# A gated scan in both directions: one score step per level instead of one per level and direction

**Profile.** One profiled execution on the slowest core, in us unless ns is written; L12 is line 12 of the kernel. 1 busy time (PEld: TensorE's weight loads), 2 busy tenths in 40 slices (PEclk: granted clock), 3 DMA queues, 4 the chain that ended last, 5 costly groups with the idle time before them and its releaser, 6 DMA issues.

```text
span 949.1 us, 10498 instructions
## 1 busy us (share of the span) xinstructions
PE 819.6 (86%) x3946; PEld 447.9 (47%) x3946; DVE 317.5 (33%) x656; ACT 154.8 (16%) x269; POOL 69.8 (7%) x64
## 2 busy tenths in 40 slices
PE   1699969988899999799999899899799897939882
PEld 0388448544455444675535445453454352505340
DVE  2120586666654427622222212212121121202116
ACT  1212342111112311211111101111111010101111
POOL 0000123344320000300000000000000000000000
PEclk9889979999999999899999989999899898969997
DMA  8962422556565277668699999999999999899901
GB/s 289 385 211 98 168 89 89 189 189 233 189 242 204 87 264 287 245 238 352 240 423 422 420 422 420 421 422 420 421 422 421 421 421 417 365 421 422 366 1 44
DMA packets 68001, 279.98 MB, mean 295 GB/s; under 512 B 8912, under 2 KB 10960, under 8 KB 43120
## 3 DMA queue, kind: packets, MB, share of 16 engines
q1 hardware_dynamic: 63888, 270.56, 71.6%
q0 software_dynamic: 2144, 5.84, 1.8%
q10 hardware_dynamic: 1920, 2.92, 0.9%
HBM read 277.69 MB, written 1.61 MB: 294 GB/s over the span
## 4 chain that ended last, share of the span: by engine, by line
PE 69%; DMA 13%; DVE 8%; issue 3%; ACT 2%; SPq 2%; POOL 2%; PEldq 0%; DVEq 0%; PEld 0%; ACTq 0%
PE bank L1694 23%; DMA up_homes<-in_w_exp_up 9%; PE bank L1720 9%; PE bank L1450 7%; PE bank L1678 5%; PE bank L1731 5%; PE bank L1457 4%; PE bank L1592 3%; PE bank L1576 3%; DMA up_homes<-in_w_ada 2%; DVE lev_e L1079 2%; PE bank L1430 2%; PE bank L1473 2%; PE bank L1602 1%; POOL lev_k L682 1%
## 5 line engine op out<-in xcount | busy, mean ns | idle before, releaser
L1694 PE MATMUL bank<-up_homes,x_g 128*64 128x512 f32 (+2 forms) x1024 | 217.5, 647 | 41.3 <-DMA up_homes<-in_w_exp_up 40.1
L1694 PEld LDWEIGHTS bank<-up_homes,x_g 128*64 128x64 f32 (+2 forms) x1024 | 72.1, 140 | 166.1 <-issue 164.4
L1457 PE MATMUL bank<-up_homes,down_homes 128*128 128x512 f32 x256 | 112.9, 594 | 2.0 <-issue 2.0
L1720 PE MATMUL bank<-down_homes,hid_t 128*32 128x512 f32 (+2 forms) x424 | 95.6, 599 | 0.7 <-ACT hid_t L912 0.7
L1324 DVE SCALAR_TENSOR_TENSOR hid<-silu_g,slot_gate,bank 128x256 f32<-128x256 f32 x29 | 13.9, 480 | 206.8 <-ACT silu_g L902 206.8
L1334 DVE TENSOR_TENSOR y_lo<-bank,y_hi 128x512 fp32r<-128x512 f32 x58 | 37.6, 687 | 119.7 <-ACT y_hi L897 119.7
L1457 PEld LDWEIGHTS bank<-up_homes,down_homes 128*128 128x128 f32 x256 | 47.4, 190 | 61.7 <-issue 61.7
L1450 PE MATMUL bank<-down_homes,up_homes 128*128 128x256 f32 x288 | 65.9, 390 | 2.3 <-DVE down_homes L1010 1.8
L1450 PEld LDWEIGHTS bank<-down_homes,up_homes 128*128 128x128 f32 x288 | 56.0, 196 | 11.3 <-issue 3.4
L682 POOL TENSOR_TENSOR lev_k<-up_homes,lev_e 128x512 f32<-128x512 f32 x28 | 47.6, 1700 | 179.7 <-ACT lev_e L828 175.7
L1678 PE MATMUL bank<-pick,h_hi 128*128 128x256 f32 x240 | 51.7, 297 | 0.0
(11 more groups left out here) (241 smaller groups left out, 793.6 us busy)
## 6 DMA issues: line engine op xcount, KB each, us to landing
up_homes<-in_w_exp_gate SPq DMA_DIRECT2D x64, 1024.0 KB, 15.0
up_homes<-in_w_exp_up SPq DMA_DIRECT2D x64, 1024.0 KB, 17.2
down_homes<-in_w_exp_down SPq DMA_DIRECT2D x53, 1024.0 KB, 17.3
up_homes<-in_w_in SPq DMA_DIRECT2D x13, 2048.0 KB, 9.1
up_homes<-in_w_ada SPq DMA_DIRECT2D x12, 2048.0 KB, 9.4
down_extra<-in_w_exp_down SPq DMA_DIRECT2D x11, 1024.0 KB, 16.4
up_homes<-in_w_out SPq DMA_DIRECT2D x2, 2048.0 KB, 10.9
up_homes<-mod_dram POOLq DMA_DIRECT2D x4, 512.0 KB, 7.1
```

What stands on the lines that cost most here:

```text
L1457: ins = mm(out[:, :], h_t[:, k, tok(h)], w[:, k, :], start=k == 0, stop=k == KD - 1)
L1694: ins = mm(gu_bank[i * m:(i + 1) * m, :].rearrange("p (b n) -> p b n", b=2), x_g[:, k, st * QUAD + i * m:st * QUAD + (i + 1) * m], w[i][:, k],
L1720: ins = mm(y_bank[h][i * m:(i + 1) * m, :], hid_t[:, f, i * m:(i + 1) * m], w[i][:, f * D + h * BANK:f * D + (h + 1) * BANK], start=f == 0 ...
```

**Timings so far.**

- median of 3 runs: 949.46 us (948.23 to 949.88)
- the profiled execution, its own time: 951.25 us
- its span, first to last instruction: 949.1 us
- PE busy: 819.6 us (86% of the span)
- DVE / ACT / POOL busy: 317.5 / 154.8 / 69.8 us
- HBM read: 277.69 MB

**Computes.**

```
f     = lb + (1 - lb) * sigmoid(z);  log_f = log(max(f, F_MIN));  k = (1 - lb) * sigmoid(-z)
b     = cumsum(log_f)                                   # along the tokens of the direction
score[t, s] = sum_d q[t, d] * exp(b[t, d] - b[s, d]) * k[s, d]      for s at or before t
o     = score @ v + (q * exp(b)) @ S0                   # forward + backward, then RMS norm, gate
```

**Change tried.** The forward and the backward step of one group and level become one step. Their masks don't overlap, and at one level the forward keys lie in the half that holds the backward queries, so one `lev_k` (forward keys in the early halves, backward keys in the late ones) and one `lev_q` (the reverse) hold both, and the same four products give both directions' scores. There are 14 level steps and the two diagonal ones. A step now has four differences of 256 columns on DVE (keys into `lev_e`, queries into `lev_eq`, which lies in `tmp`), two exponentials of 512 columns on ACT, two key products of 256 columns on POOL (each over every second run of `LEVELS[n]` columns), one query product on DVE, four products on PE and one masked copy. Steps begin with product (5,0) in place of (4,0), two with the first product of a chunk and one with the second; they end at (10,0), and the stages begin at (10,1). There are 8 masks in place of 15. Besides, the constants that order the first two experts last by load now put expert 0 behind expert 1 always.

```diff
-N_MASK = 2 * len(LEVELS) + 1
+N_MASK = len(LEVELS) + 1
-    put("tie", -(np.arange(N_EXP) / N_EXP + 2.0 * TOK * (np.arange(N_EXP) < FIXED))[None].repeat(P, 0))
-    put("own_tie", -(i / N_EXP + 2.0 * TOK * (i < FIXED))[:, None])
+    fixed_last = 2.0 * TOK * np.maximum(FIXED - i, 0)
+    put("tie", -(i / N_EXP + fixed_last)[None, :N_EXP].repeat(P, 0))
+    put("own_tie", -(i / N_EXP + fixed_last)[:, None])
...
-STEPS = [(d, g, n) for d in range(2) for g in range(G) for n in range(len(LEVELS))] + \
-        [(None, g, None) for g in range(G)]
+STEPS = [(g, n) for g in range(G) for n in range(len(LEVELS))] + [(g, None) for g in range(G)]
...
-STEP_FROM = PRODUCT_NO[("in", 4, 0)]
+STEP_FROM = PRODUCT_NO[("in", 5, 0)]
+STEPS_PER_PRODUCT = [2, 1]
...
-            between = [("step", s) for s in left[:2]]
-            left = left[2:]
+            n_now = STEPS_PER_PRODUCT[turn % len(STEPS_PER_PRODUCT)]
+            turn += 1
+            between = [("step", s) for s in left[:n_now]]
+            left = left[n_now:]
...
+        lev_eq = tmp[:, :, :].rearrange("p h t -> p (h t)").rearrange("p (a h t) -> p a h t", a=2, h=HEADS)
...
-                        nc.gpsimd.tensor_tensor(lev_k[:, at % 2], kgate[:, d, :, tok(g)], lev_e[:, at % 2],
-                                                ALU.mult).then_inc(k_ready, 1)
+                        for d in range(2):
+                            own = lambda t: t.rearrange("p h (m a i) -> p h m a i", a=2, i=LEVELS[n])[:, :, :, d, :]
+                            nc.gpsimd.tensor_tensor(own(lev_k[:, at % 2]), own(kgate[:, d, :, tok(g)]), own(lev_e[:, at % 2]),
+                                                    ALU.mult).then_inc(k_ready, 1)
...
                         nc.scalar.activation(lev_e[:, at % 2], lev_e[:, at % 2], ACT.Exp).then_inc(exp_ready, 1)
+                        nc.scalar.activation(lev_eq[:, at % 2], lev_eq[:, at % 2], ACT.Exp).then_inc(query_exp_ready, 1)
...
-                nc.vector.tensor_tensor(e[:, :, :, below, :], mid, b[:, :, :, below, :], ALU.subtract)
-                nc.vector.tensor_tensor(e[:, :, :, above, :], b[:, :, :, above, :], mid, ALU.subtract).then_inc(diff_ready, 1)
+                    dve.wait_ge(k_ready, 2 * (s - 1))
+                for d in range(2):
+                    b = halves(fgate[:, d, :, tok(g)])
+                    at = b[:, :, :, 0, half - 1:half] if d == 0 else b[:, :, :, 1, 0:1]
+                    mid = at.broadcast_to([P, HEADS, P // (2 * half), half])
+                    key, query = d, 1 - d
+                    nc.vector.tensor_tensor(e_k[:, :, :, key, :], mid, b[:, :, :, key, :], ALU.subtract)
+                    ins = nc.vector.tensor_tensor(e_q[:, :, :, query, :], b[:, :, :, query, :], mid, ALU.subtract)
+                ins.then_inc(diff_ready, 1)
...
-                    dve.wait_ge(exp_ready, s + 1)
-                    nc.vector.tensor_tensor(lev_q[:, s % 2], q_t[:, :, tok(g)], lev_e[:, s % 2], ALU.mult).then_inc(q_ready, 1)
+                    dve.wait_ge(query_exp_ready, s + 1)
+                    nc.vector.tensor_tensor(lev_q[:, s % 2], q_t[:, :, tok(g)], lev_eq[:, s % 2], ALU.mult).then_inc(q_ready, 1)
...
                     pe.wait_ge(q_ready, s + 1)
-                    pe.wait_ge(k_ready, s + 1)
+                    pe.wait_ge(k_ready, 2 * (s + 1))
```

More of the change, by code:

```diff
@@ L150, in shape_constants @@
     masks = np.zeros((P, N_MASK, P), np.float32)
[L151 to L157, removed]
+    for n, half in enumerate(LEVELS):
+        same = (i[:, None] // (2 * half)) == (i[None, :] // (2 * half))
+        masks[:, n] = same & ((i[:, None] // half) % 2 != (i[None, :] // half) % 2)
     masks[:, -1] = np.eye(P)
@@ L256 @@
 STAGES = ["scan output", "final keys", "final states", "fourier", "turn scan output"]
-STEP_FROM = PRODUCT_NO[("in", 4, 0)]
+STEP_FROM = PRODUCT_NO[("in", 5, 0)]
+STEPS_PER_PRODUCT = [2, 1]
 def schedule(steps_first):
     left, stages = list(range(len(STEPS))), list(STAGES)
+    turn = 0
     for n in range(PRODUCT_NO[("in", IN_ORDER[0], 0)], PRODUCT_NO[("in", IN_ORDER[-1], 1)] + 1):
@@ L462, in hybrid_layer @@
         forget_split, forget_log = sem("forget_split"), sem("forget_log")
-        diff_ready, exp_ready = sem("diff_ready"), sem("exp_ready")
+        diff_ready, exp_ready, query_exp_ready = sem("diff_ready"), sem("exp_ready"), sem("query_exp_ready")
         q_ready, k_ready, key_sum_ready = sem("q_ready"), sem("k_ready"), sem("key_sum_ready")
@@ L676, in _ @@
                 if what == "step":
-                    d, g, n = STEPS[at]
-                    if d is not None:
+                    g, n = STEPS[at]
+                    if n is not None:
                         pool.wait_ge(exp_ready, at + 1)
@@ L783, in stage @@
                 if name == "scan output":
-                    n_scan = 2 * G * len(LEVELS)
+                    n_scan = N_LEVEL_STEPS
                     act.wait_ge(q_ready, n_scan)
-                    act.wait_ge(k_ready, n_scan)
+                    act.wait_ge(k_ready, 2 * n_scan)
                     for d in range(2):
@@ L1068, in level_diffs @@
             def level_diffs(s):
-                d, g, n = STEPS[s]
+                g, n = STEPS[s]
                 half = LEVELS[n]
[L1072 to L1076, removed]
-                if s >= 2:
-                    dve.wait_ge(k_ready, s - 1)
-                nc.vector.tensor_tensor(e[:, :, :, below, :], mid, b[:, :, :, below, :], ALU.subtract)
-                nc.vector.tensor_tensor(e[:, :, :, above, :], b[:, :, :, above, :], mid, ALU.subtract).then_inc(diff_ready, 1)
+                halves = lambda t: t.rearrange("p h (m a i) -> p h m a i", a=2, i=half)
+                e_k, e_q = halves(lev_e[:, s % 2]), halves(lev_eq[:, s % 2])
+                if s >= 2:
+                    dve.wait_ge(k_ready, 2 * (s - 1))
[7 more added lines that the diff above has]
+                ins.then_inc(diff_ready, 1)
             def take_scores(s):
-                d, g, n = STEPS[s]
-                m = N_MASK - 1 if d is None else d * len(LEVELS) + n
+                g, n = STEPS[s]
+                m = N_MASK - 1 if n is None else n
                 use = SCRATCH_NO[("step", s)]
@@ L1462, in scan_scores @@
             def scan_scores(s):
-                d, g, n = STEPS[s]
+                g, n = STEPS[s]
                 out = scratch_for(("step", s))
-                if d is None:
+                if n is None:
                     pe.wait_ge(key_sum_ready, g + 1)
@@ L1469, in scan_scores @@
                     pe.wait_ge(q_ready, s + 1)
-                    pe.wait_ge(k_ready, s + 1)
+                    pe.wait_ge(k_ready, 2 * (s + 1))
                 for h in range(HEADS):
-                    query = q_t[:, h, tok(g)] if d is None else lev_q[:, s % 2, h, :]
+                    query = q_t[:, h, tok(g)] if n is None else lev_q[:, s % 2, h, :]
                     ins = mm(out[:, h * P:(h + 1) * P], lev_k[:, s % 2, h, :], query, start=True, stop=True)
@@ L1485, in stage @@
                     for g in range(G):
-                        pe.wait_ge(*read_out(("step", 2 * G * len(LEVELS) + g)))
+                        pe.wait_ge(*read_out(("step", N_LEVEL_STEPS + g)))
                         if g == 1:
```

3 lines of the change are left out of this document (2 added, 1 removed).

**Effect.** New time over old: 0.9774, so faster.

The changed kernel takes 927.91 us (median of 4 runs, 926.56 to 928.73), the kernel before 949.42 us on the same chip (4 runs, 948.23 to 949.88): 0.9774 of it, 95% interval 0.9757 to 0.9791. The forecast was 925.9 us, so 23.5 us faster than before where it is 21.5.

What follows compares the result with a forecast made beforehand. PE was taken to bound the kernel, working nearly all the scan and waiting 18.1 us for POOL's keys. Savings 17.2 - 1.0 + 7.4 = 23.6 us, from the 949.46 us median, gave 925.9 us; range 919.5 to 936.

Steps and rivals of the forecast that it cites:

- (4,0) to the end of ada 4: PE's first stretch, from product (4,0) through ada product 4: from 67.29 us to 50.05, 17.2 us saved.
- chunks 7 to 9 with ada products: PE's second stretch: three steps per chunk instead of four, 23.4 us per chunk, 70.2 against 69.16, 1.0 us lost.
- chunk 10 to the first projection: PE's third stretch, up to the first branch projection: five steps and two waits leave it, 7.4 us saved.
- The long wait goes, and `forget(1)` hides: At the scan's start: PE's 7.61 us wait behind forget(1) vanishes, hidden under products (4,1) and (5,0).
- Two steps behind an ada product are more than (c,0) covers: Chunks 7 to 9: the second step's keys are ready 10.55 us after the ada product; PE waits 2.27 us.
- The clock falls behind that wait: Chunks 7 to 9: PE works at the lower clock behind the second step's wait, charged 1.6 us per chunk.
- The third step is covered, by 0.4 us: Chunks 7 to 9: third step ready 18.5 us after the ada product, before (c,1) ends at 18.89.
- The experts give nothing back: Behind the first branch projection: the experts' loads move with PE, so the saved time stays saved.
- A: Rival for chunks 7 to 9: the clock holds despite the waits; gain 28.4 us, 921 us, chance 0.25.
- B: Rival: POOL's half key product costs a whole, 1.28 us more per step; 936 us, chance 0.20 including in-between cases.
- C: Rival: POOL's key products pay by run, not column; 17 ns per run cancels the gain, 20 gives 954; chance 0.05.
- D: Rival: the experts' transfers give the scan's gain back, about 949 us; chance 0.05 with other reasons for no change.

Runs made afterwards that it cites:

- e10: The changed kernel run again without any edit, in a later group of runs: 927.32 us, ratio 0.9742 to the kernel before.
- e3: The changed kernel with PE doing the four products of steps 6, 9 and 12 three times over, so it works instead of waiting: 923.82 us, ratio 0.9731.
- e5: The changed kernel with POOL doing each step's forward key product twice, the extra one into a spare buffer: 934.97 us, ratio 0.9827.
- e1: The kernel before, with its 28 level steps begun at product (5,0) in place of (4,0), nothing else changed: 946.34 us, ratio 0.9957.
- e7: The kernel before, with only the ada product's row and its store put behind the two steps of the next product: 947.32 us, ratio 0.9947.
- e2: The changed kernel with its merged steps begun at product (4,0) and forget(1) moved ahead to product (1,1): 935.37 us, ratio 0.9855.
- e6: The changed kernel with POOL's two key products moved to DVE, ahead of its query product: 918.19 us, ratio 0.965.
- e4: The changed kernel with the ada product's row (DVE) and its store (POOL) put behind the two steps of the next product: 915.61 us, ratio 0.9655.

**Why the prediction was right, and where its sum was off.**

The forecast's mechanism and its time held (925.9 against 927.91). By its three stretches, from the profiled execution:

| stretch | forecast | measured | saved, forecast | saved |
|---|---|---|---|---|
| (4,0) to the end of ada 4 | 50.05 | 50.77 | 17.2 | 16.5 |
| chunks 7 to 9 with ada products | 70.2 | 71.46 | -1.0 | -2.3 |
| chunk 10 to the first projection | 59.4 | 59.13 | 7.4 | 7.65 |
| sum | | | 23.6 | 21.85 |

The sum of the three measured stretches, 21.85, stands beside 21.5 between the medians. The profiled spans differ by more, 24.3, of which 1.87 is an earlier (4,0) and 0.56 lies behind the first projection. Whether the early start belongs to the change isn't shown. (4,0) begins at 105.25, 104.37, 105.41 and 104.89 in the changed kernel, e10, e3 and e5, and at 107.12, 105.96 and 105.73 in the kernel before, e1 and e7: kernels alike up to there lie up to 1.4 us apart, but all three with 28 steps start later than all four with merged ones. The prediction costed what differs ahead of (4,0), the smaller masks, at nothing. The first projection starts at 286.61, where 286.7 was written; that close match is luck, since the span up to (4,0) was 1.87 us shorter and the stretch 1.7 us longer than reckoned.

- **The long wait goes, and `forget(1)` hides.** Right: 0.25 us is left at step 1. e2 has the wait back when the steps begin at (4,0). Steps 0 and 1 take 2.28 us with it (126.46 to 128.74) where 1.78 stood: 0.5 of the 0.7 us by which this part came out longer.
- **Two steps behind an ada product are more than (c,0) covers.** Right, and mis-sized: 2.27 us forecast, 2.76, 2.60 and 2.98 measured. The term is POOL's pair of halves. I put it at 1.70 us from the first half's start to the second half's end, with 0.64 each and DVE's turn between; it is 1.86, and 2.09 where a run is one or two tokens long, as in chunk 7's first step and both of chunk 9. By that the second step comes 0.55, 0.32 and 0.78 us later than reckoned in the three chunks; the waits exceed 2.27 by 0.49, 0.33 and 0.71. The Trainium skill's rule, weighed in the prediction ("GPSIMD Engine Reference", section "Elementwise — side-by-side cycle accounting"), gave an estimate of 0.72 for a half and a second step 0.3 us later: the trace agrees, 722 ns, and a wait of 2.60 us where its 2.57 stood. I had taken the row's half, 0.64, and the rule was the better one. e5 shows that this term is on the path: one more half per step lengthens the stretch by 7.1 us.
- **The clock falls behind that wait.** Right, at about the forecast price: 0.92 us in the step and 0.54 to 0.73 in the product, 1.5 to 1.65 per chunk, 1.6 forecast. e3 shortens the idle time and leaves the keys' times: the rows are at full speed again. But the prediction took a rule from few rows, and the rule doesn't hold: in e10 the clock stayed up behind 2.60 us in chunk 8, and the fall in chunk 7 cost 3.0. That the three falls came, at that price, is in part luck.
- **The third step is covered, by 0.4 us.** Held only behind the slower product: it starts 0.26 us behind that. At the full clock e3 shows it covered in chunks 8 and 9, but 1.18 us late in chunk 7. There the bias row was issued 10.91 us behind the ada product's end, where I had 10.41, and DVE took it 4.6 us later, where I had 3.5: the two use up the 0.4 and more. The convolution, which I had named and given no time, had ended 0.73 us before the row came.
- **Chunk 10 to the projections.** Right, within 0.3 us.
- **The experts give nothing back.** Right: from the first branch projection to the end it is 638.19 us, 638.75 before.

Of the rivals, A (the clock holds) is what e3 and e6 bring about, and what one chunk of e10 shows; by e3's stretch it is worth 3.6 us, where 4.8 were reckoned (chunk 7 with its late bias row is in that). B (a half costs a whole) falls at 722 ns. C (POOL pays by the run) falls: 512 runs in the two instructions of step 6 add 0.23 us to the pair, 0.45 ns per run where 17 would have been needed, and halves of two tokens, with 256 runs, add as much. D falls with the unchanged rest.

What the prediction left on the table is where the next gain was: it took DVE's row ahead of the steps as given, and e4 shows that this order alone cost the merged kernel 9.5 us.

**What to carry to other kernels.**

When instructions of two directions or halves are merged, count the chain of the new, longer step against the work that hides it: here 14 steps fewer, begun later, were worth 21.5 us, and the places of one row and one transfer and the engine of one product another 12. An idle gap of 2.6 to 3.0 us cost PE slower work behind it besides its length, in five of six cases in two profiles of the changed kernel. And when work is taken from an engine's queue, ask what stands behind it with nothing else to wait for: its next transfer may go out at the very start and delay the loads there.

**What the runs showed of the hardware that was not expected.**

- The length of one idle time of PE doesn't tell by itself whether the clock falls. It was down after 2.60 us in the changed kernel, up after the same 2.60 at the same step in e10; up after 2.21 and 2.41 in e4, down after the 2.41 of the earlier trace rows. After 2.75 us and more it fell in all eight cases of chunks 7 to 9 in the changed kernel, e2, e5 and e10, after 1.53 and less in none of e3 and e6. But it also fell behind 2.00 us in e1 and e7, each time with another wait (0.75 and 1.87 us) ahead of the step before. What tips it stays open.
- Nor does the fall come at once everywhere. In the kernel before, behind idle times of 2.38 us (ahead of 897.72) and 2.63 us (ahead of 907.62), the granted clock was 1.00 in the first 0.5 us, and 0.51 and 0.50 only in the stretches from 900.0 and 909.5. The prediction read the first of these as a fall just behind.
- The lower level lasts differently long: the product behind the same wait (2.76 and 2.75 us) took 7.57 us in the changed kernel and 9.15 in e10, 7.03 at full speed.
- One fetch of 256 KB, a bias row for all partitions, issued by POOL at 1.90 us, made SP's issue beside it 4.9 us longer (12.02 against 7.11) and the first product on PE 4.6 us later.
